# Routed-expert loop of a one-core MoE layer: ScalarE and VectorE take the first third of the next weight split before the row and hidden splits

## The edit

In both bodies the split of piece 0 of block b (`hi(*now, 0)` on ScalarE, `lo(*now, 0)` on VectorE) moves ahead of the splits of the turned rows and of the turned hidden tile. Piece 1 stays behind them. No operation, wait or buffer is added or removed.

```diff
@@ ScalarE body @@
                     now = last[0] = news(i, u, 0, k)
-                    rows_hi(i, u, k)
-                    hidden_hi(i, u, k)
                     if now:
                         if isinstance(now[0], int) and now[0] == 1:
                             act.wait_ge(x1_out, 16)
                         hi(*now, 0)
+                    rows_hi(i, u, k)
+                    hidden_hi(i, u, k)
+                    if now:
                         hi(*now, 1)
                     result(i, u, k)
                     silu(i, u, k)
@@ VectorE body @@
                     now = last[0] = news(i, u, 0, k)
+                    if now:
+                        lo(*now, 0)
                     rows_lo(i, u, k)
                     hidden_lo(i, u, k)
                     if now:
-                        lo(*now, 0)
                         lo(*now, 1)
                     hidden(i, u, k)
                     if before:
```

## The program it belongs to

```python
def step(acc, blk):
    tok, w, e = blk                       # slots of one block, all of one expert
    xb = h_pad[tok]
    hid = jax.nn.silu(xb @ w_gate[e]) * (xb @ w_up[e])
    return acc.at[tok].add((hid @ w_down[e]) * w[:, None]), None
```

## Baseline

| what | value |
|---|---|
| median of 3 runs | 1761.29 us (1755.56 to 1764.51) |
| profiled execution | 1764.51 us, span 1762.7 us |
| PE, DVE, ACT, POOL busy | 1577.3, 984.9, 799.4, 292.4 us |
| high part of one weight piece (ACT L1802) | 1930 ns, x156, 294.7 us |
| low part of one weight piece (DVE L1872) | 2290 ns, x156, 352.9 us |
| xT_lo, one half (DVE L1890) | 685 ns, x136, 87.5 us |
| hT_lo (DVE L1897), 950 to 1600 us | 415 ns, x59, 24.5 us |

### Profiler output for the unedited kernel

One profiled execution on the slowest core, in us unless ns is written; L12 is line 12 of the kernel. 1 busy time (PEld: TensorE's weight loads), 2 busy tenths in 40 slices (PEclk: granted clock), 3 DMA queues, 4 the chain that ended last, 5 costly groups with the idle time before them and its releaser, 6 DMA issues. The chain is left out here.

```text
span 1762.7 us, 29229 instructions
## 1 busy us (share of the span) xinstructions
PE 1577.3 (89%) x7478; PEld 1264.8 (72%) x7479; DVE 984.9 (56%) x1260; ACT 799.4 (45%) x1056; POOL 292.4 (17%) x312
## 2 busy tenths in 40 slices
PE   4898999967998889999977799999999999999845
PEld 2787888833776768888866678887877777888732
DVE  2526832224563642333346766787776788777737
ACT  3415721134454312222213066687676677676601
POOL 1000000000000000000000123344343334433420
PEclk9898999968998989999997989999999999999969
DMA  9212022224214212323321477798788799878457
GB/s 351 79 58 74 11 77 72 72 89 156 69 57 147 96 48 96 96 96 121 130 96 57 163 280 266 253 348 308 267 318 313 258 371 345 295 245 314 171 214 298
DMA packets 114796, 316.14 MB, mean 179 GB/s; under 512 B 34158, under 2 KB 36462, under 8 KB 106024
## 3 DMA queue, kind: packets, MB, share of 16 engines
q1 hardware_dynamic: 94872, 281.01, 45.2%
q0 software_dynamic: 19856, 34.26, 5.5%
HBM read 309.93 MB, written 43.37 MB: 200 GB/s over the span
## 5 line engine op out<-in xcount | busy, mean ns | idle before, releaser
L1872 DVE TENSOR_TENSOR mlo<-wraw,mhi 128x2048 fp32r<-128x2048 f32 x156 | 352.9, 2290 | 64.8 <-ACT mhi L1802 63.4
L1802 ACT ACTIVATE mhi<-wraw 128x2048 fp32r<-128x2048 f32 x156 | 294.7, 1930 | 0.6
L229 DVE TENSOR_TENSOR wlo<-raw,whi 128x2048 fp32r<-128x2048 f32 x51 | 116.5, 2290 | 269.6 <-ACT whi L221 269.5
L221 ACT ACTIVATE whi<-raw 128x2048 fp32r<-128x2048 f32 x51 | 97.2, 1912 | 321.6 <-PE PS L236 298.1
L234 PE MATMUL PS<-mhi,xT_hi 128*128 x544 | 222.2, 408 | 1.5 <-DVE mlo L1872 1.5
L236 PE MATMUL PS<-mlo,xT_hi 128*128 x544 | 215.0, 395 | 0.0
L235 PE MATMUL PS<-mhi,xT_lo 128*128 x544 | 214.5, 394 | 0.0
L234 PE MATMUL PS<-hT_hi,whi 128*128 128x512 f32 x416 | 166.0, 399 | 22.1 <-PEq L839 7.7
L235 PE MATMUL PS<-hT_hi,wlo 128*128 128x512 f32 x416 | 165.0, 397 | 0.0
L1783 POOL DMA_INDIRECT y_dram<-ysb,slotcur x68 | 106.9, 1573 | 348.8 <-ACT ysb L1839 336.3
L236 PE MATMUL PS<-hT_lo,whi 128*128 128x512 f32 x416 | 164.4, 395 | 0.0
(11 more groups left out here) (360 smaller groups left out, 2854.0 us busy)
## 6 DMA issues: line engine op xcount, KB each, us to landing
wraw<-in_w_exp_gate_dram SPq DMA_DIRECT2D x104, 512.0 KB, 4.6
wraw<-in_w_exp_up_dram SPq DMA_DIRECT2D x104, 512.0 KB, 6.3
wraw<-in_w_exp_down_dram SPq DMA_DIRECT2D x52, 1024.0 KB, 7.7
raw<-in_w_in_dram SPq DMA_DIRECT2D x36, 1024.0 KB, 5.4
wmr<-in_w_mod_dram SPq DMA_DIRECT2D x32, 512.0 KB, 4.4
yb<-y_dram SPq DMA_DIRECT2D x8, 2048.0 KB, 23.1
wm<-in_w_mod_dram SPq DMA_DIRECT2D x8, 1024.0 KB, 12.2
raw<-in_w_branch_gla_dram SPq DMA_DIRECT2D x4, 1024.0 KB, 4.8
```

The costliest lines, as they stand in the source:

```text
L221: act.activation(whi[:, i % NSPLIT], raw[:, i % NRAW], ACT.Copy).then_inc(hi_done, 1)
L229: dve.tensor_tensor(wlo[:, i % NSPLIT], raw[:, i % NRAW], whi[:, i % NSPLIT].bitcast(F), ALU.subtract)\
L1802: act.activation(mhi[:, s, :], wraw[:, s], ACT.Copy).then_inc(mhi_done[pc], 1)
L1872: dve.tensor_tensor(mlo[:, s, :], wraw[:, s, :], mhi[:, s, :].bitcast(F), ALU.subtract).then_inc(mlo_done[pc], 1)
```

## On the chip

Slower: a run takes 0.66% more time than it did.

The changed kernel took 1768.34 us (median of 11 runs, 1762.84 to 1772.37), the kernel before in the same comparisons 1757.07 us (1752.77 to 1764.51). The ratio is 1.0066, 95% interval 1.0053 to 1.0080: slower, by 11 us. The profiled execution of the kernel before (1764.51 us) lay 7 us above that median, so the two profiled spans (1762.7 and 1767.2 us) show less of a gap than the medians do, and sums of waits of one execution are taken here as they are, with a few us of play.

A forecast was written before the change was run, and what follows sets the result against it. TensorE was taken as nearly always busy, waiting for gathered rows (19.1 us). Some 12 us would go, part given back for full DMA engines and exposed branches and reads, leaving 7: 1761 - 7 = 1754 us, range 1742 to 1768.

The forecast's parts named there:

- TensorE waits for gathered rows alone: Expert loop: TensorE is nearly always busy and waits for the gathered rows, 19.1 us in 13 waits, longest 2.7 us.
- 12 of these 19.1 us go: TensorE's 13 waits for gathered rows: each shrinks by up to 1.1 us, the small ones vanish, saving some 12 us.
- ScalarE idles 1.42 us, and the piece goes into it: ScalarE before the turned rows: a 1.93 us piece fills 1.42 us idle; rows split about 0.5 us later, nobody waiting.
- hidden in ScalarE's idle time: ScalarE in the expert loop: the loop's branches and table reads, hidden before, come into view, part of the gain given back.
- 5 us of 12 given back: Gather waits: nearly full DMA engines and exposed branches and table reads cut the some 12 us gain to 7 us.
- The result 1.1 to 1.4 us earlier, and scatter and gather with it: ScalarE's result copy comes about 1.1 to 1.4 us earlier, so the scatter and the next gather behind it do too.
- The other side: VectorE's piece 0 before the hidden low part leaves 0.4 us to spare; lag could give 1769 us; slower, chance 0.15.

## Review

### Why the prediction was wrong

**Main cause.** At the head of each pair of blocks ScalarE's sequencer reads four table values, 2.4 us. Before the change they ran beside ScalarE's wait for the turned rows. The change puts a weight piece behind them and ahead of the rows, so the piece cannot use that time: it starts late (52.5 us of waits in 20 iterations, where there were none), and rows, hidden tile and result queue behind it. With two of the four reads taken out and the changed order kept, the kernel took 1757.2 us, 0.16% over the kernel before (interval -0.02 to 0.33%), where the change as made costs 0.66%; with two more it took 1791.4 us. In the order before, the same two reads taken out changed nothing that can be measured (1752.2 us, ratio 0.9994, interval 0.9978 to 1.0010).

**That TensorE waits for gathered rows alone, and that 12 of these 19.1 us go: not borne out.** The profiled executions show 19.1 us of them before and 13.8 us after, 5 us less, and the one before was itself 7 us slower than the median, so even that gain is not shown. A new wait before the down product took 9.7 us, and with it the product began 13 us late in sum.

**The step that failed: ScalarE idles 1.42 us, and the piece goes into it.** The row of that gap names TensorE as the releaser, and the prediction took the gap as free. In the trace of the kernel before, the reads fill it from 1177.9 to 1180.2 us, and ScalarE's next work starts at 1180.40 us: there was no free time in the first iteration of a pair. The prediction did name table reads "hidden in ScalarE's idle time" but put them, together with fuller DMA queues, at 5 us of 12 given back. Two of the four reads alone were worth 0.50% of the time in the changed order, 9 us.

**The result 1.1 to 1.4 us earlier, and scatter and gather with it: half right.** In the second iteration of a pair the result was done at 5.56 instead of 7.04 us after the first turn of the rows, 1.5 us earlier. In the first, behind four reads, it was done at 7.00 instead of 7.27 us on average and at 7.15 instead of 7.13 in the median, so not earlier; with two of the reads taken out it was done at 5.87 us, the gain that was forecast. Behind it GpSimd took longer for the scatter and the gather beside VectorE's weight pieces (2.04 instead of 1.76 us and 2.22 instead of 1.03 us in the median), so the gather's issue was over at 4.71 instead of 4.11 us into the second iterations, later and not earlier. The prediction had no term for that.

**The other side: the place of the wait was right, its reason, its size and its chance were not.** The prediction had the hidden low part ready 0.4 us before the down product wants it, because of VectorE's piece ahead of it, and priced a further lag at 0.2 us in 40 blocks, 8 us, with no gain beside it: 1769 us, against 1768.3 us measured. That these two lie so close is luck. Its rows came from a second iteration of a pair, and in those nothing waited (`hT_lo` ready at 5.56 us). What happened was 14 waits of 0.7 us, only in first iterations, where ScalarE's four reads came on top and `hT_lo` was ready at 6.70 us on average against the 6.6 us at which TensorE wants it. With 0.4 us to spare on an engine fed by another one that was itself judged wrongly, a chance of 0.15 was too low. With VectorE's order put back, that wait was gone, and the kernel still took 1762.5 us, 6.7 us over the kernel before. The result was no later there than before the change, the scatter behind it was issued in 2.52 instead of 1.76 us, and the gather 0.6 us later; which of these makes the 6.7 us is open.

**What is settled less well.** With two of the four reads taken out of both kernels, the changed order lies 5 us above the order before (1757.2 against 1752.2 us), and the two intervals overlap. Whether those few us are the two reads that are left in front of piece 0 (30.7 us of waits remain), or the slower issues on GpSimd, was not tried. Nor was it tried how much of the 11 us the slower issues make while all four reads stand: no run takes them away and leaves the order on VectorE.

### What to carry to other kernels

Before work is moved into an engine's idle time, look at what that engine's own sequencer does in it: a row's releaser is only what came last, and loop heads, branches and register reads can fill the same gap without counting as busy. Keep such reads beside a wait or a long instruction, or keep the values in registers; halving a head of 2.4 us gained 0.06%, within the noise, while the reads ran beside a wait, and 0.5% once work stood behind them. And when lateness is removed from one consumer, check where else it goes: splitting the hidden tile first removed nearly all waits before the down product and made the kernel slower, 1777 us.

### What the hardware did that was not expected

- A read of a table value into a register takes 0.28 us, with its bounds check and arithmetic 0.6 us, on ScalarE's sequencer, and now and then far more: 0.94 us at 1261.4 us in the changed kernel, and 1.36 us at most there.
- The issue of an indirect gather by GpSimd took 1.03 to 1.05 us, unless it began while VectorE subtracted a weight piece, with two SBUF inputs: then it took 2.21 to 3.05 us, without an exception in the loops of the kernel before (2 of 63 gathers) and the changed kernel (28 of 63). In the changed kernel with VectorE's order put back it was 4 of 63. The issue of a scatter took 1.01 us alone; beside such a piece it took 1.77 us on average in the kernel before and 2.12 us in the changed one.
- Some waits of TensorE cost more than their length. In the kernel before, after a wait of 1.90 us for gathered rows, the granted clock was 0.50 of full speed (1.2 GHz) from 1200.97 to 1204.38 us, and the down product began at 8.3 instead of 6.6 us. Four of the 13 waits before, of 1.9 to 2.7 us, were followed by such a stretch, 6.3 us in sum that no wait row shows; after the change it was two, 3.3 us.
